# Exclusive-or steps in the top-k threshold search, and the bias mask built on GpSimd

## The chip, the cores and the metric

The kernel runs on the 8 cores of one Trainium2 chip. Every core works on one of the eight batch elements with its own copy of the program; the cores exchange nothing. The metric is the device time of the slowest core in microseconds.

## The reference, cut to what matters

A decoder block of one layer on x of 8 x 2048 x 1024: a state-space branch and a sparse attention branch, merged by gates, and a feed-forward part. The change lies in the attention branch. For every query an index score against every key is computed with four index heads, the 256 highest scores are kept, and attention runs over these keys alone:

```python
def block(args):                       # 128 queries
    visible = key_pos[None, :] <= pos_q[:, None]
    rel = relu(einsum('bqhd,bsd->bqhs', qib, kif))
    iscore = einsum('bqhs,bqh->bqs', rel, wib * w_scale)
    iscore = where(visible[None], iscore, -inf)
    _, idx = lax.top_k(iscore, 256)
    ...
    p = softmax(logits of the chosen keys); o = p @ v
```

## The kernel before, in words

The program is a list of operations that Python writes in one order (`P.pe`, `P.act`, `P.dve`, `P.pool`, `P.dma`); each engine gets its own operations of that list in exactly that order. Every operation names the keys that it reads and writes. A helper turns these into semaphore waits, for two operations of the same engine as well (TensorE alone is excepted): who writes a key waits for its last writer and for the readers since then.

The phases stand one after another with barriers between them: normalisation and first projection, state-space branch, `phase_c` (projections of queries, keys and index), `phase_attn`, merge, output projection, feed-forward. The change touches `phase_attn` alone.

`phase_attn` has 16 query tiles of 128 rows. Tiles 0 and 1 see at most 256 keys and need no search. The other 14 form seven groups k = 0 to 6 of two tiles g = 0, 1 (tile number 2 + 2k + g); a tile sees Sv = 128 (tile + 1) keys, from 384 to 2048. For a group there are three steps:

- `idx` (lines 783 to 805), once per tile: TensorE, ScalarE (Relu) and GpSimd make the scores in pieces of up to 512 keys. GpSimd does per piece four TENSOR_SCALAR (lines 798 and 801, the product with the head's weight) and three TENSOR_TENSOR (line 803, the sum), and one for the causal mask (line 805). The scores `isc[k % 2][g]` have two sets of buffers.
- `topk_group` (lines 807 to 849), all on VectorE, for both tiles together: one count of scores >= 0 per tile (line 813), the sign masks and candidate bits (lines 815 to 821), and 31 steps from bit 30 down to bit 0. A step makes the candidate threshold of both tiles (line 824), counts per tile the scores that reach it (line 826: one pass over the scores with an accumulated sum, and the read of the accumulator), and updates the threshold by three small operations on 128 x 2 numbers (lines 829 to 831). Behind the steps, per tile: mark and count the scores above the threshold (838, 840), mark those equal to it (841), a running sum over these (843), the choice of as many as are missing to 256 (845), the sum of both marks (847), and the additive mask `bias[k % 2][g]` of 0 or -30000 (848).
- `attn` (from line 851), once per tile: TensorE, ScalarE. Line 872 makes the logits, line 876 adds the mask by a matmul, line 878 takes the exponential, line 880 multiplies with the values. It can't begin before its tile's mask is there.

The order of the list, by the last loop of `phase_attn`: `idx` of group 0, `topk_group(0)`, tiles 0 and 1 of `attn`, and then for each k: `idx` of group k+1, `topk_group(k+1)`, `attn` of the two tiles of group k. `cum` (running sum) and `gtb` (marks) exist once. The merge follows `attn` of the last tile behind a barrier.

Of the kernel before, what the change touches and what calls it, by code (L numbers as in the profile page):

```python
# [6 lines left out]
F32 = mybir.dt.float32  # L7
BF16 = mybir.dt.bfloat16
I32 = mybir.dt.int32
AF = mybir.ActivationFunctionType  # L10
ALU = mybir.AluOpType
# [12 lines left out]
NEG = -30000.0  # L24
# [194 lines left out]
def build_nc(dbg=()):  # L219
    nc = bass.Bass("TRN2", target_bir_lowering=False)  # L220
    P = Prog(nc)
# [518 lines left out]
    def phase_attn():  # L740
        S = Region(arena, SCR0, SCR1)
        G = 2
        isc = [[S.take([128, L], F32) for _ in range(G)] for _ in range(2)]
        bias = [[S.take([128, L], BF16) for _ in range(G)] for _ in range(2)]
        cum = S.take([128, L], F32)
        gtb = S.take([128, L], BF16)
# [5 lines left out]
        oh = [S.take([128, 8, 64], BF16) for _ in range(2)]  # L752
        NB_ = 31
        BITS = S.take([128, NB_], I32)
        LOW = S.take([128, NB_], I32)
        CI = S.take([128, 2], I32)
        CB = S.take([128, G, NB_], I32)
        T31 = S.take([128, NB_], I32)
        n0 = S.take([128, G], F32)
        sig_f = S.take([128, G], F32)  # L760
        smask = S.take([128, G], I32)
        nsm = S.take([128, G], I32)
        Pk = S.take([128, G], I32)
        cand = S.take([128, G], I32)
        cnt = S.take([128, G], F32)
        dd = S.take([128, G], F32)
        mm_ = S.take([128, G], I32)
        ngt = S.take([128, G], F32)
        rsel = S.take([128, G], F32)
        ps_s = psall[:, 4 * 512:6 * 512]  # L770
        zrhs = ident4.rearrange("p a b -> p (a b)")
        KSEL = 256
        for j in range(NB_):
            bb = 30 - j
            P.pool(lambda e, j=j, bb=bb: e.memset(BITS[:, j:j + 1], 1 << bb), writes=['BITS'])
            P.pool(lambda e, j=j, bb=bb: e.memset(LOW[:, j:j + 1], (1 << bb) - 1), writes=['LOW'])
        P.pool(lambda e: e.memset(CI[:, 0:1], -2147483648), writes=['CI'])
        P.pool(lambda e: e.memset(CI[:, 1:2], -1), writes=['CI'])

        def tile_of(k, g):  # L780
            return 2 + 2 * k + g
# [25 lines left out]
        def topk_group(k):  # L807
            gp = k % 2
            tiles = [tile_of(k, g) for g in range(G)]
            Svs = [128 * (qt + 1) for qt in tiles]  # L810
            kIs = [('isc', gp, g) for g in range(G)]
            for g in range(G):
                P.dve(lambda e, g=g: e.tensor_scalar(out=gtb[:, 0:Svs[g]], in0=isc[gp][g][:, 0:Svs[g]], scalar1=0.0, scalar2=None, op0=ALU.is_ge, op1=ALU.add, accum_out=n0[:, g:g + 1]),
                      reads=[kIs[g]], writes=['gtb', 'n0'])
            P.dve(lambda e: e.tensor_single_scalar(out=sig_f, in_=n0, scalar=float(KSEL), op=ALU.is_lt), reads=['n0'], writes=['sig_f'])
            P.dve(lambda e: e.tensor_single_scalar(out=smask, in_=sig_f, scalar=-1.0, op=ALU.mult), reads=['sig_f'], writes=['smask'])
            P.dve(lambda e: e.tensor_scalar(out=nsm, in0=smask, scalar1=CI[:, 1:2], scalar2=None, op0=ALU.bitwise_xor), reads=['smask', 'CI'], writes=['nsm'])
            P.dve(lambda e: e.tensor_scalar(out=Pk, in0=smask, scalar1=CI[:, 0:1], scalar2=None, op0=ALU.bitwise_and), reads=['smask', 'CI'], writes=['Pk'])
            for g in range(G):
                P.dve(lambda e, g=g: e.tensor_scalar(out=T31, in0=LOW, scalar1=smask[:, g:g + 1], scalar2=None, op0=ALU.bitwise_and), reads=['LOW', 'smask'], writes=['T31'])  # L820
                P.dve(lambda e, g=g: e.scalar_tensor_tensor(out=CB[:, g, :], in0=BITS, scalar=nsm[:, g:g + 1], in1=T31, op0=ALU.bitwise_and, op1=ALU.bitwise_or),
                      reads=['BITS', 'nsm', 'T31'], writes=['CB'])
            for j in range(NB_):
                P.dve(lambda e, j=j: e.tensor_tensor(out=cand, in0=Pk, in1=CB[:, :, j], op=ALU.bitwise_or), reads=['Pk', 'CB'], writes=['cand'])  # L824
                for g in range(G):
                    P.dve(lambda e, g=g: e.tensor_scalar(out=gtb[:, 0:Svs[g]], in0=isc[gp][g][:, 0:Svs[g]], scalar1=cand[:, g:g + 1].bitcast(F32), scalar2=None,  # L826
                                                         op0=ALU.is_ge, op1=ALU.add, accum_out=cnt[:, g:g + 1]),
                          reads=[kIs[g], 'cand'], writes=['gtb', 'cnt'])
                P.dve(lambda e: e.scalar_tensor_tensor(out=dd, in0=cnt, scalar=float(KSEL), in1=sig_f, op0=ALU.is_ge, op1=ALU.not_equal), reads=['cnt', 'sig_f'], writes=['dd'])  # L829
                P.dve(lambda e: e.tensor_single_scalar(out=mm_, in_=dd, scalar=-1.0, op=ALU.mult), reads=['dd'], writes=['mm'])  # L830
                P.dve(lambda e, j=j: e.scalar_tensor_tensor(out=Pk, in0=mm_, scalar=BITS[:, j:j + 1], in1=Pk, op0=ALU.bitwise_and, op1=ALU.bitwise_or),  # L831
                      reads=['mm', 'BITS', 'Pk'], writes=['Pk'])
            for g in range(G):
                Sv = Svs[g]
                iscb, biasb = isc[gp][g], bias[gp][g]
                kI, kB = kIs[g], ('bias', gp, g)
                thr = Pk[:, g:g + 1].bitcast(F32)
                P.dve(lambda e, Sv=Sv, iscb=iscb, thr=thr, g=g: e.tensor_scalar(out=gtb[:, 0:Sv], in0=iscb[:, 0:Sv], scalar1=thr, scalar2=None, op0=ALU.is_gt, op1=ALU.add, accum_out=ngt[:, g:g + 1]),
                      reads=[kI, 'Pk'], writes=['gtb', 'ngt'])
                P.dve(lambda e, g=g: e.tensor_scalar(out=rsel[:, g:g + 1], in0=ngt[:, g:g + 1], scalar1=-1.0, scalar2=float(KSEL), op0=ALU.mult, op1=ALU.add), reads=['ngt'], writes=['rsel'])  # L840
                P.dve(lambda e, Sv=Sv, iscb=iscb, thr=thr: e.tensor_scalar(out=iscb[:, 0:Sv], in0=iscb[:, 0:Sv], scalar1=thr, scalar2=None, op0=ALU.is_equal),
                      reads=[kI, 'Pk'], writes=[kI])
                P.dve(lambda e, Sv=Sv, iscb=iscb: e.tensor_tensor_scan(out=cum[:, 0:Sv], data0=iscb[:, 0:Sv], data1=iscb[:, 0:Sv], initial=0.0, op0=ALU.add, op1=ALU.max),
                      reads=[kI], writes=['cum'])
                P.dve(lambda e, Sv=Sv, iscb=iscb, g=g: e.scalar_tensor_tensor(out=cum[:, 0:Sv], in0=cum[:, 0:Sv], scalar=rsel[:, g:g + 1], in1=iscb[:, 0:Sv], op0=ALU.is_le, op1=ALU.mult),
                      reads=['cum', 'rsel', kI], writes=['cum'])
                P.dve(lambda e, Sv=Sv: e.tensor_tensor(out=cum[:, 0:Sv], in0=cum[:, 0:Sv], in1=gtb[:, 0:Sv], op=ALU.add), reads=['cum', 'gtb'], writes=['cum'])
                P.dve(lambda e, Sv=Sv, biasb=biasb: e.tensor_scalar(out=biasb[:, 0:Sv], in0=cum[:, 0:Sv], scalar1=-NEG, scalar2=NEG, op0=ALU.mult, op1=ALU.add),  # L848
                      reads=['cum'], writes=[kB])

        def attn(qt):
            b = qt % 2
# [43 lines left out]
        idx(2)  # L896
        idx(3)
        topk_group(0)
        attn(0)
        attn(1)  # L900
        for k in range(NG):
            if k + 1 < NG:
                idx(tile_of(k + 1, 0))
                idx(tile_of(k + 1, 1))
                topk_group(k + 1)
            attn(tile_of(k, 0))
            attn(tile_of(k, 1))
# [8 lines left out]
    if 'stop_s5' not in dbg:  # L916
        phase_c()
        P.barrier()
        phase_attn()
        dump("yaT", yaT, [128, 4, L])  # L920
# [184 lines left out]
```

How the kernel before makes its waits and increments, by code:

```python
        def run(ename, eng):  # L152
            for op in self.ops:
                if op['eng'] != ename:
                    continue
                for (k, v) in op['waits']:
                    if k[0] == 'e':
                        eng.wait_ge(esem[k[1]], semval[(k[1], v)])
                    else:
                        sk = k[1]
                        if self.dma_kind[sk] == 'group':
                            eng.wait_ge(dsem[sk], 16 * len(self.dma_lists[sk]))
                        else:
                            eng.wait_ge(dsem[sk], 16 * v)
                if op['fn'] is None:
                    continue
                inst = op['fn'](eng)
                if op['dma'] is not None:
                    inst.then_inc(dsem[op['dma']], 16)
                elif (ename, op['seq']) in semval:
                    inst.then_inc(esem[ename], 1)
```

## Time and profile before

| what | value |
|---|---|
| median of the 2 runs | 3130.35 us (3109.26 to 3151.44) |
| profiled execution, its own time | 3117.61 us |
| its span, slowest core | 3116.1 us (cores 3097.5 to 3116.1) |
| busy, share of the span | PE 52%, VectorE (DVE) 51%, ScalarE (ACT) 18%, GpSimd (POOL) 19% |
| `phase_attn` | from 945 to 2259 us of the span |

The profile's page gives the busy time of each engine over the whole span, the span in slices, the chain of work that ended last and the costliest groups of instructions. DVE is VectorE, POOL is GpSimd, PE is TensorE, ACT is ScalarE. L826 is line 826 of the kernel. All tiles are views of one big buffer, so that the rows name it `arena` for nearly every operand; the line tells them apart.

### The profile page before, as it was taken

What the parts mean: (1) busy time and instruction counts of PE and PEld (TensorE: products, weight loads), DVE (VectorE), ACT (ScalarE), POOL (GpSimd) and SP (SyncE); (2) the same over time, 40 slices, a digit from 0 to 9 for tenths busy, and PEclk for the clock granted to TensorE, in tenths of its full rate; (3) what the DMA queues carried; (4) which work ended last, traced back from release to release, by engine and by line L of the source; (5) the groups of instructions that cost most, each with busy time, mean ns of one, the idle gap of its engine ahead of it and who ended that gap; (6) DMA issues with size and microseconds to landing.
All of it is one profiled execution on the core that took longest, in us unless ns stands there. A gap on an engine that the chain in (4) does not pass through costs nothing.

```text
span 3116.1 us, 28081 instructions; the slowest of 8 cores (3097.5 to 3116.1 us)
## 1 busy us (share of the span) xinstructions
PE 1615.3 (52%) x8598; PEld 677.2 (22%) x8598; DVE 1590.7 (51%) x2822; ACT 572.4 (18%) x1025; POOL 607.2 (19%) x693
## 2 busy tenths in 40 slices
PE   4124444444583124152441624505559689959986
PEld 2012222222241001010110201101124334424432
DVE  4164444444245788888888888883014251101110
ACT  4000101010243112122230321202212141100100
POOL 0035353534005030404041060000000002200210
PEclk8555555555695555555555555555579899979998
DMA  5100000000100000000000000000050238855863
GB/s 129 12 1 1 1 1 1 1 1 1 27 1 1 1 0 0 1 1 0 1 1 0 1 0 1 0 0 1 0 81 1 48 95 75 80 88 75 75 85 78
DMA packets 133268, 75.08 MB, mean 24 GB/s; under 512 B 105728, under 2 KB 120576, under 8 KB 133120
## 3 DMA queue, kind: packets, MB, share of 16 engines
q0 software_dynamic: 111760, 46.68, 13.2%
q1 hardware_dynamic: 21360, 26.61, 2.9%
q8 instruction: 71, 1.16, 0.2%
q14 instruction: 77, 0.63, 0.1%
HBM read 111.55 MB, written 8.39 MB: 38 GB/s over the span
## 4 chain that ended last, share of the span: by engine, by line
DVE 39%; PE 34%; issue 8%; DMA 7%; ACT 5%; POOL 4%; DVEq 1%; SPq 1%; ACTq 0%; POOLq 0%
DVE arena L826 21%; PE psall L1059 5%; PE psall L1041 4%; PE psall L1044 4%; PE psall L629 4%; DVE arena L413 4%; POOL arena L413 3%; PE psall L589 3%; DMA arena<-w_ffn_down 3%; DVE arena L831 2%; DMA arena<-w_in 2%; PE psall L954 2%; PE psall L948 2%; DVE arena L829 2%; DVE arena L830 2%
## 5 line engine op out<-in xcount | busy, mean ns | idle before, releaser
L826 DVE TENSOR_SCALAR_CACHE_REDUCE arena<-arena 128x384 bf16<-128x384 f32 (+13 forms) x434 | 642.1, 1479 | 56.5 <-DVE arena L824 2.9
L876 PE MATMUL psall<-arena 128*128 128x512 bf16 x270 | 164.3, 608 | 479.1 <-DVE arena L848 479.1
L413 DVE TENSOR_TENSOR arena<-arena 128x512 f32<-128x512 f32 (+10 forms) x351 | 269.8, 797 | 206.2 <-ACT arena L595 103.5
L413 POOL TENSOR_TENSOR arena<-arena 128x512 f32<-128x512 f32 (+8 forms) x208 | 266.7, 1298 | 380.5 <-ACT arena L595 191.8
L878 ACT ACTIVATE arena<-psall 128x1024 bf16<-128x1024 f32 x136 | 139.1, 1023 | 844.8 <-PE psall L876 843.6
L1059 PE MATMUL psall<-arena 128*128 128x512 bf16 x704 | 161.0, 393 | 68.7 <-DMA arena<-w_ffn_down 68.7
L1047 DVE TENSOR_TENSOR arena<-arena,psall 128x512 bf16<-128x512 f32 x88 | 60.5, 687 | 255.4 <-PE psall L1044 255.4
L880 PE MATMUL psall<-arena 128*128 128x65 bf16 x1088 | 81.2, 240 | 186.1 <-ACT arena L878 186.1
L1041 PE MATMUL psall<-arena 128*128 128x512 bf16 x704 | 168.0, 382 | 7.9 <-DMA arena<-w_ffn_gate 7.9
L1044 PE MATMUL psall<-arena 128*128 128x512 bf16 x704 | 167.3, 381 | 0.0
L872 PE MATMUL psall<-arena 64*128 64x512 bf16 x272 | 164.3, 605 | 0.0
L876 PEld LDWEIGHTS psall<-arena 128*128 128x128 bf16 x270 | 28.3, 105 | 597.2 <-issue 597.2
L798 POOL TENSOR_SCALAR arena<-arena 128x512 f32<-128x512 f32 (+3 forms) x38 | 24.3, 639 | 640.4 <-ACT arena L796 636.2
L629 PE MATMUL psall<-arena 128*128 128x128 bf16 x544 | 136.5, 409 | 0.0
L803 POOL TENSOR_TENSOR arena<-arena 128x512 f32<-128x512 f32 (+3 forms) x114 | 128.7, 1129 | 16.9
L794 PE MATMUL psall<-arena 64*128 64x512 bf16 (+3 forms) x152 | 72.4, 541 | 112.9 <-ACT arena L796 105.6
L1061 DVE TENSOR_TENSOR arena<-psall,arena 128x512 f32<-128x512 f32 x32 | 22.1, 692 | 208.3 <-PE psall L1059 208.3
L560 PE MATMUL psall<-arena 128*32 128x128 bf16 x512 | 17.1, 306 | 210.1 <-DVE arena L413 210.1
L1046 ACT ACTIVATE arena<-psall 128x512 f32<-128x512 f32 x88 | 52.5, 597 | 367.4 <-PE psall L1041 367.4
L958 DVE TENSOR_TENSOR arena<-arena,psall 128x512 f32<-128x512 f32 x32 | 22.0, 688 | 188.5 <-ACT arena L956 153.3
L880 PEld LDWEIGHTS psall<-arena 128*128 128x128 bf16 x1088 | 63.3, 126 | 251.4 <-issue 251.4
L589 PE MATMUL psall<-arena 32*128 32x128 bf16 x512 | 108.3, 406 | 0.2 <-issue 0.2
(197 smaller groups left out, 2314.7 us busy)
## 6 DMA issues: line engine op xcount, KB each, us to landing
arena<-x SPq DMA_DIRECT2D x32, 512.0 KB, 3.9
arena<-w_ffn_gate POOLq DMA_DIRECT2D x44, 256.0 KB, 5.2
arena<-w_ffn_up POOLq DMA_DIRECT2D x44, 256.0 KB, 5.4
arena<-w_ffn_down POOLq DMA_DIRECT2D x4, 2816.0 KB, 23.0
y<-arena SPq DMA_DIRECT2D x32, 256.0 KB, 2.0
arena<-w_in POOLq DMA_DIRECT2D x2, 2048.0 KB, 32.7
arena<-w_in POOLq DMA_DIRECT2D x2, 1024.0 KB, 17.0
arena<-w_out POOLq DMA_DIRECT2D x1, 2048.0 KB, 20.4
```

Source lines behind the costliest of these rows:

```text
L413: P.on(eng, lambda e: e.tensor_tensor(out=out, in0=a, in1=b_, op=op), reads=rk, writes=wk)
L589: P.pe(lambda e, sp_=sp_, reg=reg, i=i, WB=WB, ct=ct: e.matmul(psS[:, reg:reg + NM], lhsT=WB[32 * sp_:32 * sp_ + 32, i, :], rhs=uTv[32 * s ...
L629: P.pe(lambda e, j=j, i=i, ct=ct: e.matmul(psY[:, j * NM:(j + 1) * NM], lhsT=KT[:, j - i, :], rhs=uTv[:, ct, i, :], start=False, stop=Fals ...
L803: P.pool(lambda e, c0=c0, c1=c1, w=w, iscb=iscb: e.tensor_tensor(out=iscb[:, c0:c1], in0=iscb[:, c0:c1], in1=tmpi[:, 0:w], op=ALU.add), re ...
L826: P.dve(lambda e, g=g: e.tensor_scalar(out=gtb[:, 0:Svs[g]], in0=isc[gp][g][:, 0:Svs[g]], scalar1=cand[:, g:g + 1].bitcast(F32), scalar2=None,
L872: P.pe(lambda e, half=half, ksl=ksl, qsl=qsl, last=(bsrc is None): e.matmul(ps_s[:, half * 512:(half + 1) * 512], lhsT=kT[:, ksl], rhs=qT[ ...
L876: P.pe(lambda e, half=half, bsrc=bsrc: e.matmul(ps_s[:, half * 512:(half + 1) * 512], lhsT=bsrc, rhs=ident4, start=False, stop=True), read ...
L878: P.act(lambda e, pb=pb: e.activation(out=PT[pb], in_=ps_s, func=AF.Exp, scale=0.125), reads=['ps4', 'ps5'], writes=[('PT', pb)])
L880: P.pe(lambda e, h=h, pb=pb, kt=kt, last=(kt == qt): e.matmul(ps[6 + h // 4][:, (h % 4) * 65:(h % 4) * 65 + 65], lhsT=PT[pb][:, h * 128:(h ...
L1041: P.pe(lambda e, kc=kc, wb=wb, csl=csl, bg=bg: e.matmul(ps[bg], lhsT=Wg[wb][:, kc, :], rhs=xn2T[:, kc, csl], start=(kc == 0), stop=(kc == 7)),
L1044: P.pe(lambda e, kc=kc, wb=wb, csl=csl, bu=bu: e.matmul(ps[bu], lhsT=Wu[wb][:, kc, :], rhs=xn2T[:, kc, csl], start=(kc == 0), stop=(kc == 7)),
L1059: P.pe(lambda e, fc=fc, t8=t8, pb=pb: e.matmul(ps[pb], lhsT=hT[:, fc, t8 * 128:(t8 + 1) * 128], rhs=Wd[:, fc, :], start=(fc == 0), stop=(f ...
```

## The change

The search starts from `Pk` = 0, or all ones where fewer than 256 scores are >= 0, and a step tries `Pk` with one bit flipped; a copy under a predicate takes the candidate over. The sign masks and the tables behind them are gone. The counts write their marks into the tile's `bias` buffer in place of `gtb`, and have a key of their own for each tile. The operations of lines 845 to 848 become four on GpSimd, which are issued where the three stood; a read of the keys `gtb` and `cum` is added to line 838's operation.

```diff
-        LOW = ...; CI = ...; CB = ...; T31 = ...; smask = ...; nsm = ...; mm_ = ...
 for j in range(NB_):
     P.pool(... memset(BITS[:, j:j + 1], 1 << bb), writes=['BITS'])
-    P.pool(... memset(LOW[:, j:j + 1], (1 << bb) - 1), writes=['LOW'])
-P.pool(... memset(CI[:, 0:1], -2147483648)); P.pool(... memset(CI[:, 1:2], -1))
...
 for g in range(G):
-    P.dve(tensor_scalar(out=gtb, in0=isc, 0.0, is_ge, add, accum_out=n0[:, g]), reads=[isc g], writes=['gtb', 'n0'])
+    P.dve(tensor_scalar(out=bias[gp][g], in0=isc, 0.0, is_ge, add, accum_out=n0[:, g]), reads=[isc g], writes=[('n0', g), ('bias', gp, g)])
 P.dve(tensor_single_scalar(out=sig_f, in_=n0, 256, is_lt))
-P.dve(smask = sig_f * -1); P.dve(nsm = smask ^ CI[:, 1:2]); P.dve(Pk = smask & CI[:, 0:1])
-for g in range(G):
-    P.dve(T31 = LOW & smask[:, g]); P.dve(CB[:, g, :] = (BITS & nsm[:, g]) | T31)
+P.dve(Pk = sig_f * -1)
 for j in range(NB_):
-    P.dve(tensor_tensor(out=cand, in0=Pk, in1=CB[:, :, j], bitwise_or))
+    P.dve(tensor_scalar(out=cand, in0=Pk, scalar1=BITS[:, j:j + 1], bitwise_xor))
     for g in range(G):
-        P.dve(tensor_scalar(out=gtb, in0=isc, cand[:, g], is_ge, add, accum_out=cnt[:, g]), writes=['gtb', 'cnt'])
+        P.dve(tensor_scalar(out=bias[gp][g], in0=isc, cand[:, g], is_ge, add, accum_out=cnt[:, g]), writes=[('cnt', g), ('bias', gp, g)])
-    P.dve(scalar_tensor_tensor(out=dd, in0=cnt, 256, in1=sig_f, is_ge, not_equal))
-    P.dve(mm = dd * -1)
-    P.dve(scalar_tensor_tensor(out=Pk, in0=mm, BITS[:, j:j + 1], in1=Pk, bitwise_and, bitwise_or))
+    P.dve(tensor_single_scalar(out=dd, in_=cnt, 256, is_ge))
+    P.dve(copy_predicated(out=Pk, mask=dd.bitcast(I32), data=cand))
 for g in range(G):
     P.dve(tensor_scalar(out=gtb, in0=isc, thr, is_gt, add, accum_out=ngt[:, g]),
-          reads=[isc g, 'Pk'], writes=['gtb', 'ngt'])
+          reads=[isc g, 'Pk', 'gtb', 'cum'], writes=['gtb', 'ngt'])
     ...
-    P.dve(scalar_tensor_tensor(out=cum, in0=cum, rsel[:, g], in1=isc, is_le, mult))
-    P.dve(tensor_tensor(out=cum, in0=cum, in1=gtb, add))
-    P.dve(tensor_scalar(out=bias, in0=cum, 30000, -30000, mult, add))
+    P.pool(tensor_scalar(out=cum, in0=cum, rsel[:, g], 0.0, is_le, add), reads=['cum', 'rsel'], writes=['cum'])
+    P.pool(tensor_tensor(out=cum, in0=cum, in1=isc, mult), reads=['cum', isc g], writes=['cum'])
+    P.pool(tensor_tensor(out=cum, in0=cum, in1=gtb, add), reads=['cum', 'gtb'], writes=['cum'])
+    P.pool(tensor_scalar(out=bias, in0=cum, 30000, -30000, mult, add), reads=['cum'], writes=[('bias', gp, g)])
```

## Rows read from the trace of the kernel before

**Rows 1.** The page: the chain that ended last, by line.
```profile
DVE arena L826 21%; PE psall L1059 5%; PE psall L1041 4%; PE psall L1044 4%; PE psall L629 4%; DVE arena L413 4%; POOL arena L413 3%; PE psall L589 3%; DMA arena<-w_ffn_down 3%; DVE arena L831 2%; DMA arena<-w_in 2%; PE psall L954 2%; PE psall L948 2%; DVE arena L829 2%; DVE arena L830 2%
```

**Rows 2.** VectorE by windows, 31 steps of each group: start:end, length, busy.
```profile
...
1919.36:2105.54 186.18, 163.95 (x248) 0.50 0.00 0
sum 998.68, DVE 845.10; mean DVE 120.73
```

**Rows 3.** VectorE's timeline, the last step of group 6: start, length, line, operation.
```profile
2099.56 0.16 DVE L824 TENSOR_TENSOR arena<-arena 128x2 int32<-128x2 int32 x1
2099.85 2.21 DVE L826 TENSOR_SCALAR_CACHE_REDUCE arena<-arena 128x1920 bf16<-128x1920 f32 x1
2101.98 0.08 DVE L826 DVE_READ_ACCUMULATOR arena<-arena 128x1 f32 x1
2102.19 2.35 DVE L826 TENSOR_SCALAR_CACHE_REDUCE arena<-arena 128x2048 bf16<-128x2048 f32 x1
...
2104.65 0.16 DVE L829 SCALAR_TENSOR_TENSOR arena<-arena 128x2 f32<-128x2 f32 x1
2104.92 0.17 DVE L830 TENSOR_SCALAR arena<-arena 128x2 int32<-128x2 f32 x1
2105.19 0.22 DVE L831 SCALAR_TENSOR_TENSOR arena<-arena 128x2 int32<-128x2 int32 x1
```

**Rows 4.** VectorE's timeline behind these steps, first tile of group 6.
```profile
2107.87 0.15 DVE L840 TENSOR_SCALAR arena<-arena 128x1 f32<-128x1 f32 x1
2107.94 1.21 DVE L841 TENSOR_SCALAR arena<-arena 128x1920 f32<-128x1920 f32 x1
2109.25 4.16 DVE L843 TENSOR_TENSOR_SCAN arena<-arena 128x1920 f32<-128x1920 f32 x1
```

**Rows 5.** GpSimd by windows, from first to last score operation of groups 1 to 6.
```profile
...
1796.82:1856.39 59.57, 51.95 (x58) 0.50 0.00 0
sum 252.49, POOL 218.33; mean POOL 36.39
```

**Rows 6.** Waits in `phase_attn`: who waited for whom, us, times, longest.
```profile
POOL arena L798 <- ACT arena L796: 636.2, 6, 149.2
```

**Rows 7.** VectorE by lines, 945 to 2104 us: busy, mean ns, idle before.
```profile
L826 DVE TENSOR_SCALAR_CACHE_REDUCE arena<-arena 128x384 bf16<-128x384 f32 (+13 forms) x434 | 642.1, 1479 | 56.5 <-DVE arena L824 2.9
L831 DVE SCALAR_TENSOR_TENSOR arena<-arena 128x2 int32<-128x2 int32 x216 | 68.3, 316 | 24.9 <-DVE arena L830 3.2
...
L813 DVE TENSOR_SCALAR_CACHE_REDUCE arena<-arena 128x384 bf16<-128x384 f32 (+13 forms) x14 | 19.8, 1417 | 22.9 <-POOL arena L805 22.1
L845 DVE SCALAR_TENSOR_TENSOR arena<-arena 128x384 f32<-128x384 f32 (+11 forms) x12 | 16.2, 1352 | 1.4
...
L847 DVE TENSOR_TENSOR arena<-arena 128x384 f32<-128x384 f32 (+11 forms) x12 | 15.5, 1292 | 1.2
...
L848 DVE TENSOR_SCALAR arena<-arena 128x384 bf16<-128x384 f32 (+11 forms) x12 | 8.7, 727 | 1.8 <-DVE arena L847 1.4
L821 DVE SCALAR_TENSOR_TENSOR arena<-arena 128x31 int32<-128x31 int32 x14 | 3.5, 251 | 1.5
```

**Rows 8.** GpSimd by lines, each shape apart, whole span.
```profile
L803 POOL TENSOR_TENSOR arena<-arena 128x512 f32<-128x512 f32 x84 | 106.2, 1264 | 12.5
...
L801 POOL TENSOR_SCALAR arena<-arena 128x512 f32<-128x512 f32 x84 | 58.1, 692 | 9.6 <-POOL arena L803 9.6
...
L413 POOL TENSOR_TENSOR arena<-arena 128x512 bf16<-128x512 f32 x32 | 44.6, 1395 | 106.6 <-PE psall L636 101.7 <-POOL arena L413 2.5
...
L803 POOL TENSOR_TENSOR arena<-arena 128x128 f32<-128x128 f32 x9 | 4.1, 454 | 1.3
L801 POOL TENSOR_SCALAR arena<-arena 128x128 f32<-128x128 f32 x9 | 3.4, 372 | 1.0 <-POOL arena L803 1.0
...
L776 POOL MEMSET arena<- 128x1 int32 x31 | 3.0, 98 | 0.7 <-POOL arena L775 0.3
```

**Rows 9.** TensorE's timeline behind the last search: `attn` begins.
```profile
2119.49 0.58 PE L876 MATMUL psall<-arena 128*128 128x512 bf16 x1 [99.20 <-DVE arena L848]
```

More of the change, by code:

```diff
@@ L754, in phase_attn @@
         BITS = S.take([128, NB_], I32)
[L755 to L758, printed above, removed]
         n0 = S.take([128, G], F32)
         sig_f = S.take([128, G], F32)
-        smask = S.take([128, G], I32)
-        nsm = S.take([128, G], I32)
         Pk = S.take([128, G], I32)
@@ L766, in phase_attn @@
         dd = S.take([128, G], F32)
-        mm_ = S.take([128, G], I32)
         ngt = S.take([128, G], F32)
@@ L775, in phase_attn @@
             P.pool(lambda e, j=j, bb=bb: e.memset(BITS[:, j:j + 1], 1 << bb), writes=['BITS'])
-            P.pool(lambda e, j=j, bb=bb: e.memset(LOW[:, j:j + 1], (1 << bb) - 1), writes=['LOW'])
-        P.pool(lambda e: e.memset(CI[:, 0:1], -2147483648), writes=['CI'])
-        P.pool(lambda e: e.memset(CI[:, 1:2], -1), writes=['CI'])
         def tile_of(k, g):
@@ L812, in topk_group @@
             for g in range(G):
[L813 to L816, printed above, removed]
@@ L817, in topk_group @@
-            P.dve(lambda e: e.tensor_scalar(out=nsm, in0=smask, scalar1=CI[:, 1:2], scalar2=None, op0=ALU.bitwise_xor), reads=['smask', 'CI'], writes=['nsm'])
-            P.dve(lambda e: e.tensor_scalar(out=Pk, in0=smask, scalar1=CI[:, 0:1], scalar2=None, op0=ALU.bitwise_and), reads=['smask', 'CI'], writes=['Pk'])
-            for g in range(G):
-                P.dve(lambda e, g=g: e.tensor_scalar(out=T31, in0=LOW, scalar1=smask[:, g:g + 1], scalar2=None, op0=ALU.bitwise_and), reads=['LOW', 'smask'], writes=['T31'])
-                P.dve(lambda e, g=g: e.scalar_tensor_tensor(out=CB[:, g, :], in0=BITS, scalar=nsm[:, g:g + 1], in1=T31, op0=ALU.bitwise_and, op1=ALU.bitwise_or),
-                      reads=['BITS', 'nsm', 'T31'], writes=['CB'])
+                P.dve(lambda e, g=g: e.tensor_scalar(out=bias[gp][g][:, 0:Svs[g]], in0=isc[gp][g][:, 0:Svs[g]], scalar1=0.0, scalar2=None, op0=ALU.is_ge, op1=ALU.add, accum_out=n0[:, g:g + 1]),
+                      reads=[kIs[g]], writes=[('n0', g), ('bias', gp, g)])
@@ L823, in topk_group @@
+            P.dve(lambda e: e.tensor_single_scalar(out=sig_f, in_=n0, scalar=float(KSEL), op=ALU.is_lt), reads=[('n0', g) for g in range(G)], writes=['sig_f'])
+            P.dve(lambda e: e.tensor_single_scalar(out=Pk, in_=sig_f, scalar=-1.0, op=ALU.mult), reads=['sig_f'], writes=['Pk'])
             for j in range(NB_):
-                P.dve(lambda e, j=j: e.tensor_tensor(out=cand, in0=Pk, in1=CB[:, :, j], op=ALU.bitwise_or), reads=['Pk', 'CB'], writes=['cand'])
+                P.dve(lambda e, j=j: e.tensor_scalar(out=cand, in0=Pk, scalar1=BITS[:, j:j + 1], scalar2=None, op0=ALU.bitwise_xor), reads=['Pk', 'BITS'], writes=['cand'])
@@ L825, in topk_group @@
                 for g in range(G):
-                    P.dve(lambda e, g=g: e.tensor_scalar(out=gtb[:, 0:Svs[g]], in0=isc[gp][g][:, 0:Svs[g]], scalar1=cand[:, g:g + 1].bitcast(F32), scalar2=None,
+                    P.dve(lambda e, g=g: e.tensor_scalar(out=bias[gp][g][:, 0:Svs[g]], in0=isc[gp][g][:, 0:Svs[g]], scalar1=cand[:, g:g + 1].bitcast(F32), scalar2=None,
                                                          op0=ALU.is_ge, op1=ALU.add, accum_out=cnt[:, g:g + 1]),
-                          reads=[kIs[g], 'cand'], writes=['gtb', 'cnt'])
@@ L829, in topk_group @@
[L829 to L832, printed above, removed]
+                          reads=[kIs[g], 'cand'], writes=[('cnt', g), ('bias', gp, g)])
@@ L833, in topk_group @@
+                P.dve(lambda e: e.tensor_single_scalar(out=dd, in_=cnt, scalar=float(KSEL), op=ALU.is_ge), reads=[('cnt', g) for g in range(G)], writes=['dd'])
+                P.dve(lambda e: e.copy_predicated(out=Pk, mask=dd.bitcast(I32), data=cand), reads=['dd', 'cand', 'Pk'], writes=['Pk'])
             for g in range(G):
@@ L838, in topk_group @@
                 P.dve(lambda e, Sv=Sv, iscb=iscb, thr=thr, g=g: e.tensor_scalar(out=gtb[:, 0:Sv], in0=iscb[:, 0:Sv], scalar1=thr, scalar2=None, op0=ALU.is_gt, op1=ALU.add, accum_out=ngt[:, g:g + 1]),
-                      reads=[kI, 'Pk'], writes=['gtb', 'ngt'])
+                      reads=[kI, 'Pk', 'gtb', 'cum'], writes=['gtb', 'ngt'])
                 P.dve(lambda e, g=g: e.tensor_scalar(out=rsel[:, g:g + 1], in0=ngt[:, g:g + 1], scalar1=-1.0, scalar2=float(KSEL), op0=ALU.mult, op1=ALU.add), reads=['ngt'], writes=['rsel'])
@@ L844, in topk_group @@
                       reads=[kI], writes=['cum'])
[L845 to L849, printed above, removed]
+                P.pool(lambda e, Sv=Sv, g=g: e.tensor_scalar(out=cum[:, 0:Sv], in0=cum[:, 0:Sv], scalar1=rsel[:, g:g + 1], scalar2=0.0, op0=ALU.is_le, op1=ALU.add),
+                       reads=['cum', 'rsel'], writes=['cum'])
+                P.pool(lambda e, Sv=Sv, iscb=iscb: e.tensor_tensor(out=cum[:, 0:Sv], in0=cum[:, 0:Sv], in1=iscb[:, 0:Sv], op=ALU.mult), reads=['cum', kI], writes=['cum'])
+                P.pool(lambda e, Sv=Sv: e.tensor_tensor(out=cum[:, 0:Sv], in0=cum[:, 0:Sv], in1=gtb[:, 0:Sv], op=ALU.add), reads=['cum', 'gtb'], writes=['cum'])
+                P.pool(lambda e, Sv=Sv, biasb=biasb: e.tensor_scalar(out=biasb[:, 0:Sv], in0=cum[:, 0:Sv], scalar1=-NEG, scalar2=NEG, op0=ALU.mult, op1=ALU.add),
+                       reads=['cum'], writes=[kB])
         def attn(qt):
```

## The prediction

> **What bounds the kernel now.** I read the chain that ended last first. Its largest single line is 826, the counting passes of the search, with a fifth of the span, and lines 829 to 831 are in it too [rows 1]; so in `phase_attn` VectorE sets the end. Next the windows: the 31 steps of the seven groups take 998.7 us together, the last group's 186.2 us [rows 2]. Then the lines of VectorE: line 813, which opens a group, was idle 22.9 us in all, 22.1 of it behind GpSimd's line 805 [rows 7]; that is the wait for group 0's scores, and the other six groups begin with no wait. Their scores, 252.5 us of GpSimd's time (59.6 us for group 6) [rows 5], are made while VectorE searches the group before. GpSimd itself waits 636 us in six waits for ScalarE to deliver the first piece [rows 6], since TensorE and ScalarE have `attn` of an earlier group ahead of it. So scores and `attn` lie beside the search; what is added to VectorE's chain moves the end one for one, up to the last `attn`, which starts when the mask is there [rows 9].
>
> **The change part by part.** All times are for the profiled execution: 3117.6 us, of which 3116.1 are the span and 1.5 lie around it, which I leave as they are. It lies 12.7 us under the median of the two runs, well inside their distance of 42 us, so I add nothing for that.
>
> *Scores behind the mask build, the term that decides.* GpSimd takes its operations in list order: `idx` of group k, the four operations for each tile of group k, `idx` of group k+1. The first of the four needs the running sum of group k, so it waits until VectorE has finished the 31 steps; queued behind it is all of `idx` of group k+1, and the next search waits for that. Before, these scores were made during the search of group k; now they can only begin when it is over. With two score buffers free this is an order, not a lack of room. The price is the whole of rows 5: +252.5 us for groups 1 to 6. TensorE and ScalarE have the first piece ready by then, and the windows of rows 5 start with GpSimd's first operation, so nothing is counted twice; GpSimd is busy 218.3 of the 252.5 us, hence the pace is its own.
>
> *The mask build.* GpSimd's TENSOR_SCALAR took 372 ns for 128 and 692 ns for 512 elements, TENSOR_TENSOR 454 and 1264 ns [rows 8]: 265 ns + 0.833 ns per element, and 184 ns + 2.109 ns. Dependent operations stand 0.15 us apart (12.5 us before 84 of line 803). For a tile of S keys three operations, up to the last write of `cum`, are 0.93 us + 5.05 ns S, all four 1.35 us + 5.885 ns S. Tile 1's line 838 now reads `cum` and waits for the third operation of tile 0; the next scores wait for all four of tile 1. Over groups 0 to 5 S sums to 6144 (tile 0) and 6912 (tile 1): 6 x 0.93 + 31.0 = 36.6 and 6 x 1.35 + 40.7 = 48.8, and four hand-overs of 0.15 us per group 3.6: 89.0 us. VectorE loses twelve each of lines 845, 847 and 848: 16.2 + 15.5 + 8.7 busy and 4.4 idle, 44.8 us [rows 7]. Net +44.2. Not shown are a compare on GpSimd, a bf16 input and a bf16 result together. The nearest row with a bf16 result took 1395 against 1264 ns [rows 8], a tenth more; I take the f32 prices. Bounds: all four operations at the single-input rate (33 us less), or half as much again (45 us more).
>
> *The last group.* Its mask decides when the last two tiles of `attn` begin. Before, the running sum ended at 2113.41 [rows 4] and TensorE began at 2119.49 [rows 9]: 6.1 us. Now 1.35 + 11.3 for S = 1920, and two hand-overs, 12.95: +6.9. The second tile's mask is then some 20 us later, under the first tile's `attn`.
>
> *A step of the search.* Undisturbed [rows 3]: candidate to count 0.29, count to count 2.34 for a pass of 2.21, then 2.46, 0.27, 0.27 and 0.32. Gone is line 830's step, 0.27. The exclusive-or takes a number per partition, as line 831 does (0.22), where line 824 took 0.16: -0.06. The compare costs like line 830, 0.01 more than line 829. A copy under a predicate is not in the trace; its nearest row, with three operands of 128 x 2 numbers, is line 831, which it replaces: 0. Its ends are 0.16 and the 0.25 of line 821 [rows 3, 7]. The second count no longer waits for the first; what that gives has its bounds in no gain and in 0.21, since line 841, which does not need line 840, starts 0.08 us before its end [rows 4]; I take the 0.13 that the gap is. Sum 0.27 + 0.13 - 0.06 - 0.01 = 0.33 us, times 217 steps: -72 us, with ends of 0.14 (-30) and 0.52 (-113).
>
> The Trainium skill (VectorE: DVE Perf Modes, The DRAIN you can't avoid) says that a semaphore after each VectorE operation costs nothing extra against one at the end. By it the 0.13 is no gain and the sum 28 us higher. Rows 3 and 4 differ here: with the wait the second starts 0.13 us behind the end, without one before it.
>
> *Disturbance.* The counts sum to 642.1 us [rows 7]; with 1.39 us a step for the rest (rows 3: 5.95 less 2.21 and 2.35) 217 steps make 943.7 us, and rows 2 has 998.7. Group 6, with no GpSimd beside it, has 1.7 us over 31 x 5.95; seven times that is 12, and the other 43 us are steps stretched while GpSimd made scores: line 831 took 0.316 us on average [rows 7] and 0.22 alone [rows 3]. GpSimd now rests during the steps: -43 (bounds 0 and -43).
>
> *Small things.* Six mask operations less per group, about 0.28 each with their gap (line 821 took 0.25 [rows 7]): 7 x 1.7 = -11.9. From group 1 on, the first tile's opening count lies under the second tile's scores: nearly half of 19.8 us [rows 7], -9. 33 memsets of 98 ns [rows 8], which GpSimd did ahead of the first scores, with their gaps: -3.6.
>
> **Sum:** 252.5 + 44.2 + 6.9 - 72 - 43 - 11.9 - 9 - 3.6 = +164 us; 3117.6 + 164 = 3282 us. `attn` doesn't become the bound: TensorE and ScalarE do `attn` of group k-1 beside the search of group k, and in all of `phase_attn` had six waits' worth of slack ahead of GpSimd [rows 6], over 100 us a group on average.
>
> **Rivals.**
> 1. *The scores stay beside the search.* If GpSimd made the scores of k+1 before the mask of k, the 252.5 would stay hidden, the disturbance would remain, and the opening counts too: 44.2 + 6.9 - 72 - 11.9 - 3.6 = -36, 3081 us, not slower. For it: GpSimd is 80% idle over the span, and was done with the scores long before the search ended. Against: the list order, and nothing reorders it. It decides by how much of the 252.5 is exposed: at 88 us the change is neutral.
> 2. *The mask builds are hidden as well*, under the next search: 3117.6 - 44.8 + 6.9 - 72 - 11.9 - 3.6 = 2992 us, faster. For it: VectorE loses work. Against: `cum` and `gtb` exist once, and tile 1 waits for tile 0's build. The Trainium skill (Perfetto Trace Analysis, Optimizing Scalar/DVE Operations) says that with VectorE saturated, moving work to ScalarE or even GpSimd can make sense; by that rule it would go this way.
> 3. *The steps get no cheaper*, since the copy under a predicate costs what the removed operation and wait gave: +72, 3354 us. For it: no row shows that operation. Against: everything on 128 x 2 numbers took 0.16 to 0.22 us [rows 3].
> 4. *GpSimd's four are half as dear again*: +45 and +6 for the last group, 3333 us. For it: mixed types. Against: a tenth in the nearest row.
>
> **How the numbers follow.** My forecast has 0.82, rivals 1 and 2 0.04 and 0.02, 3 and 4 0.06 each. The forecast's own ends: 33 us and 41 us less, 45 and 42 more, which hardly come together; with some room for the runs' spread I give 3212 to 3352, which takes in rival 4 and falls just short of 3. A measurement of this kernel can tell about 2% from no change, 63 us; 3282 is 4.8% over the median. Slower by more than 2% needs some 164 of the 252.5 us exposed: forecast, 3 and 4, 0.94. Within 2%: rival 1, 0.04. Faster: rival 2, 0.02.
>
> **What would show it.** Right: line 813 idle behind GpSimd's line 805 in all groups, 250 us and more; gaps on VectorE of some 29 to 72 us between two searches with GpSimd busy in them; GpSimd idle during the steps, and line 826's steps even, near 5.6 us in the last group; tile 1's line 838 waiting up to 11 us. Wrong: GpSimd's score operations inside a search's steps (rival 1); steps of 5.9 us or more (rival 3); GpSimd's two-input operations well over 4.2 us for 1920 elements (rival 4).

## The result and the profile after

The changed kernel took 3285.0 us at the median of 11 executions against 3118.3 us of 10 for the kernel before. Three of the 11 (3329 us and more) and one of the 10 (3225 us) were slow executions, which either kernel has now and then, and the ratio leaves these out: 1.0519, 95% interval 1.0473 to 1.0565. It is slower by 5%; the forecast was 3282 us. The profiled execution took 3278.5 us, 160.9 more than that of before.

The page's chain by line, and the waits in `phase_attn` (who waited for whom, us in all, times, longest). Lines have moved: 803 is the opening count (813 before), 808 to 814 the step (824 to 831), 820 the marks (838), 825 the running sum (843), 827 to 831 GpSimd's four, 788 to 795 GpSimd's scores (798 to 805), 859 the mask's matmul (876).

```profile
DVE arena L810 19%; PE psall L1042 5%; PE psall L1024 4%; PE psall L1027 4%; PE psall L629 4%; DVE arena L413 4%; POOL arena L793 4%; POOL arena L413 3%; PE psall L589 3%; DMA arena<-w_ffn_down 3%; POOL arena L791 2%; PE psall L937 2%; DMA arena<-w_in 2%; POOL arena L827 2%; PE psall L931 2%
```
```profile
POOL arena L827 <- DVE arena L825: 933.2, 14, 181.9
...
DVE arena L803 <- POOL arena L795: 332.1, 14, 45.7
...
DVE arena L820 <- POOL arena L830: 68.0, 7, 15.4
```

GpSimd's scores (793, 791) are now in the chain, where [rows 1] had none. GpSimd waits in 14 places for VectorE's running sum, 933 us in all, where it had waited for ScalarE [rows 6]; and VectorE waits for GpSimd, 332 us ahead of the opening counts and 68 us ahead of the second tile's marks. Only the 22 us for group 0 were there before [rows 7].

GpSimd's timeline at the end of group 5 shows the queue (start, length; idle before in brackets):

```profile
2008.08 6.30 POOL L827 TENSOR_SCALAR arena<-arena 128x1792 f32<-128x1792 f32 x1 [6.02 <-DVE arena L825]
2014.54 3.95 POOL L829 TENSOR_TENSOR arena<-arena 128x1792 f32<-128x1792 f32 x1
2018.63 3.57 POOL L830 TENSOR_TENSOR arena<-arena 128x1792 f32<-128x1792 f32 x1
2022.37 1.68 POOL L831 TENSOR_SCALAR arena<-arena 128x1792 bf16<-128x1792 f32 x1 [0.17 <-POOL arena L830]
2024.03 0.69 POOL L788 TENSOR_SCALAR arena<-arena 128x512 f32<-128x512 f32 x1
```

The first score operation of group 6 starts as the mask's last operation ends. GpSimd's windows over the scores of groups 1 to 6 have the old length [rows 5], and TensorE begins `attn` of the last group later (scan end 2265.55 us, from the row of line 825 below):

```profile
2024.03:2083.79 59.76, 51.87 (x59) 0.50 0.00 1
sum 252.71, POOL 218.00; mean POOL 36.33
```
```profile
2282.88 0.58 PE L859 MATMUL psall<-arena 128*128 128x512 bf16 x1 [89.19 <-POOL arena L831]
```

The 31 steps of each group by windows, and the last step of group 6 on VectorE's timeline with what follows, against [rows 2] and [rows 3]:

```profile
2086.94:2257.67 170.73, 156.51 (x217) 0.50 0.00 0
sum 847.84, DVE 748.43; mean DVE 106.92
```
```profile
2252.16 0.23 DVE L808 TENSOR_SCALAR arena<-arena 128x2 int32<-128x2 int32 x1
2252.52 2.21 DVE L810 TENSOR_SCALAR_CACHE_REDUCE arena<-arena 128x1920 bf16<-128x1920 f32 x1
2254.65 0.08 DVE L810 DVE_READ_ACCUMULATOR arena<-arena 128x1 f32 x1
2254.65 2.34 DVE L810 TENSOR_SCALAR_CACHE_REDUCE arena<-arena 128x2048 bf16<-128x2048 f32 x1
...
2257.11 0.17 DVE L813 TENSOR_SCALAR arena<-arena 128x2 f32<-128x2 f32 x1
2257.38 0.17 DVE L814 COPY_PREDICATED arena<-arena 128x2 int32<-128x2 int32 x1
...
2261.39 4.16 DVE L825 TENSOR_TENSOR_SCAN arena<-arena 128x1920 f32<-128x1920 f32 x1
```

The steps give back 998.68 - 847.84 = 150.8 us. A step of the last group takes 170.73 / 31 = 5.51 us with its pauses, where it had taken 186.18 / 31 = 6.01. The second count starts with the first's accumulator read, 2.13 us behind the first, where it had been 2.34.

### The profile page after: what moved, and what is told of

Read it like the earlier page. It is cut to its first block, busy times and chain, and to the rows that moved or that the text cites. A ratio compares the mean times of both kernels' runs of the same rounds, so it can differ in the third digit from the quotient of the medians.

```text
span 3276.9 us, 27200 instructions; the slowest of 8 cores (3261.1 to 3276.9 us)
## 1 busy us (share of the span) xinstructions
PE 1590.1 (49%) x8477; PEld 676.4 (21%) x8598; DVE 1434.6 (44%) x2521; ACT 572.9 (17%) x1025; POOL 755.0 (23%) x716
## 4 chain that ended last, share of the span: by engine, by line
DVE 32%; PE 32%; POOL 14%; issue 8%; DMA 7%; ACT 5%; DVEq 1%; SPq 1%; POOLq 0%; another core or an unknown queue 0%; ACTq 0%
DVE arena L810 19%; PE psall L1042 5%; PE psall L1024 4%; PE psall L1027 4%; PE psall L629 4%; DVE arena L413 4%; POOL arena L793 4%; POOL arena L413 3%; PE psall L589 3%; DMA arena<-w_ffn_down 3%; POOL arena L791 2%; PE psall L937 2%; DMA arena<-w_in 2%; POOL arena L827 2%; PE psall L931 2%
## 5 line engine op out<-in xcount | busy, mean ns | idle before, releaser
L827 POOL TENSOR_SCALAR arena<-arena 128x384 f32<-128x384 f32 (+13 forms) x14 | 61.1, 4366 | 933.2 <-DVE arena L825 933.2
L786 ACT ACTIVATE arena<-psall 128x512 f32<-128x512 f32 (+3 forms) x152 | 80.1, 544 | 686.3 <-POOL arena L788 577.5
L1042 PE MATMUL psall<-arena 128*128 128x512 bf16 x690 | 160.5, 394 | 68.2 <-DMA arena<-w_ffn_down 67.5
L859 PE MATMUL psall<-arena 128*128 128x512 bf16 x243 | 148.0, 609 | 89.2 <-POOL arena L831 89.2
L1024 PE MATMUL psall<-arena 128*128 128x512 bf16 x690 | 166.6, 382 | 9.1 <-DMA arena<-w_ffn_gate 8.4
L1027 PE MATMUL psall<-arena 128*128 128x512 bf16 x690 | 165.8, 381 | 0.7
L803 DVE TENSOR_SCALAR_CACHE_REDUCE arena<-arena 128x384 bf16<-128x384 f32 (+13 forms) x14 | 19.9, 1420 | 332.1 <-POOL arena L795 332.1
L784 PEld LDWEIGHTS psall<-arena 64*128 64x128 bf16 x152 | 15.6, 106 | 705.1 <-issue 705.1
L863 PEld LDWEIGHTS psall<-arena 128*128 128x128 bf16 x1088 | 63.2, 126 | 271.3 <-issue 271.3
L1014 POOL DMA_DIRECT2D arena<-w_ffn_gate x44 | 38.5, 876 | 338.3 <-PE psall L1024 237.5
```

The lines of the kernel that those rows point to most:

```text
L827: P.pool(lambda e, Sv=Sv, g=g: e.tensor_scalar(out=cum[:, 0:Sv], in0=cum[:, 0:Sv], scalar1=rsel[:, g:g + 1], scalar2=0.0, op0=ALU.is_le, o ...
L859: P.pe(lambda e, half=half, bsrc=bsrc: e.matmul(ps_s[:, half * 512:(half + 1) * 512], lhsT=bsrc, rhs=ident4, start=False, stop=True), read ...
L863: P.pe(lambda e, h=h, pb=pb, kt=kt, last=(kt == qt): e.matmul(ps[6 + h // 4][:, (h % 4) * 65:(h % 4) * 65 + 65], lhsT=PT[pb][:, h * 128:(h ...
L1024: P.pe(lambda e, kc=kc, wb=wb, csl=csl, bg=bg: e.matmul(ps[bg], lhsT=Wg[wb][:, kc, :], rhs=xn2T[:, kc, csl], start=(kc == 0), stop=(kc == 7)),
L1027: P.pe(lambda e, kc=kc, wb=wb, csl=csl, bu=bu: e.matmul(ps[bu], lhsT=Wu[wb][:, kc, :], rhs=xn2T[:, kc, csl], start=(kc == 0), stop=(kc == 7)),
L1042: P.pe(lambda e, fc=fc, t8=t8, pb=pb: e.matmul(ps[pb], lhsT=hT[:, fc, t8 * 128:(t8 + 1) * 128], rhs=Wd[:, fc, :], start=(fc == 0), stop=(f ...
```

## The experiments

Two theories: by the *order* theory the loss comes from the place of the mask build in GpSimd's list, ahead of the next group's scores; by the *price* theory from the build being slow on GpSimd.

**One copy behind the search, in the kernel before.** The order alone, with no build on GpSimd.

```diff
+ P.pool(tensor_copy(out=ptiny, in_=rsel), reads=['rsel', ('bias', gp, 0), ('bias', gp, 1)], writes=['ptiny'])   # end of topk_group
```


> The kernel before with one GpSimd copy of 128 x 2 numbers behind each group's search, which waits for the mask; nothing else is moved. Theory (order): it holds the next group's scores back just as the build does: +253 - 43 - 10 and one copy of some 0.2 us a group, 3118 + 201 = 3319 us, 3295 to 3340. Rival (price): there is no build on GpSimd, so nothing is lost: 3118 us, within 10 us.

Measured: 3314.1 us, against 3116.0 for the kernel before on the same chip. The waits, the last small operation of a step and the sum of the windows over the 31 steps of each group, taken as in [rows 2], in this run (lines are one higher than before: 832 stands for 831, 814 for the opening count 813, 806 for 805; 851 is the copy, 849 the mask):

```profile
POOL arena L851 <- DVE arena L849: 1114.4, 7, 219.4
...
DVE arena L814 <- POOL arena L806: 269.2, 14, 29.5
```
```profile
L832 DVE SCALAR_TENSOR_TENSOR arena<-arena 128x2 int32<-128x2 int32 x217 | 47.9, 221 | 25.0 <-DVE arena L831 3.2
```
```profile
sum 953.72, DVE 800.18; mean DVE 114.31
```

A copy of two columns costs 198 us, because it waits and the scores are queued behind it. The opening counts wait 269 us for the scores. The steps are undisturbed: the last small operation takes 221 ns on average, where [rows 7] had 316 beside the scores, and the steps together take 953.7 us for 998.7 [rows 2]. Price alone is out; the order does most of the damage.

**Scores one group earlier, in the changed kernel.** The build stays on GpSimd, with its price.

```diff
-    if k + 1 < NG: idx(k + 1, 0); idx(k + 1, 1); topk_group(k + 1)
+    if k + 1 < NG:
+        if k + 2 < NG: idx(k + 2, 0); idx(k + 2, 1)
+        topk_group(k + 1)          # idx of group 1 stands ahead of topk_group(0)
```


> The changed kernel with the scores of a group issued one group earlier, so that GpSimd's list has scores of k+1, mask build of k, scores of k+2. Theory (order): the 253 us of scores lie beside the search again, and the second tile's build (65 us over six groups) lies under the next search too; given back are about 10 us of opening counts and 30 to 50 us of small operations stretched beside GpSimd. 3278 - 253 - 65 + 10 + 40 = 3010 us, 2980 to 3050, faster than before by 3%. Rival (price): the build's slowness is what costs, and the order matters little: no more than 65 us come back, 3215 us or more.

Measured: 3037.1 us, ratio to the kernel before 0.9724 (0.9652 to 0.9795). The order makes the same work 248 us faster than the changed kernel and faster than the kernel before. It came 27 us above the 3010 that I had written; waits, VectorE's lines and the sum of the steps' windows show why:

```profile
DVE arena L820 <- POOL arena L830: 67.9, 7, 15.3
...
DVE arena L803 <- POOL arena L795: 21.7, 2, 14.4
```
```profile
L808 DVE TENSOR_SCALAR arena<-arena 128x2 int32<-128x2 int32 x217 | 87.3, 402 | 23.7 <-DVE arena L814 1.0
L813 DVE TENSOR_SCALAR arena<-arena 128x2 f32<-128x2 f32 x217 | 54.9, 253 | 23.8 <-DVE arena L810 0.9
```
```profile
sum 909.96, DVE 810.75; mean DVE 115.82
```

The wait for the scores is that of group 0 again (21.7 us). But GpSimd now works beside the steps, with the build too, and the exclusive-or takes 402 ns on average for 228 undisturbed. The steps take 62 us more than the changed kernel's 847.8, where I had put 40; that is most of the 27. In the timelines of VectorE and GpSimd at the start of group 6 an operation on two columns ends when GpSimd's does:

```profile
1841.10 2.13 DVE L805 TENSOR_SCALAR arena<-arena 128x2 f32<-128x2 f32 x1
...
1843.61 3.73 DVE L808 TENSOR_SCALAR arena<-arena 128x2 int32<-128x2 int32 x1
1847.47 2.21 DVE L810 TENSOR_SCALAR_CACHE_REDUCE arena<-arena 128x1920 bf16<-128x1920 f32 x1
```
```profile
1836.91 6.30 POOL L827 TENSOR_SCALAR arena<-arena 128x1792 f32<-128x1792 f32 x1 [6.02 <-DVE arena L825]
1843.36 3.96 POOL L829 TENSOR_TENSOR arena<-arena 128x1792 f32<-128x1792 f32 x1
1847.46 3.59 POOL L830 TENSOR_TENSOR arena<-arena 128x1792 f32<-128x1792 f32 x1
```

Line 805 ends at 1843.23 and line 827 at 1843.21; line 808 at 1847.34 and line 829 at 1847.32; each time GpSimd's operation had begun first. The counting pass beside line 830 keeps its 2.21 us. The Trainium skill (SBUF — State Buffer, Who interferes with whom) describes such an exclusive hold of ports that VectorE and GpSimd share; these rows agree for the small operations.

**The new search alone**, with the mask on VectorE and the old order.

```diff
- P.pool(...) x4                     # lines 827 to 831
+ P.dve(scalar_tensor_tensor(...)); P.dve(tensor_tensor(...)); P.dve(tensor_scalar(...))   # lines 845 to 848 of before
```


> The new search with the mask built on VectorE as before, old order. Theory: each of the 217 steps is 0.47 us shorter (5.48 against 5.95 us in the last group), 102 us, the masks' setup 12 us and the memsets 4 us: 3118 - 118 = 3000 us, 2985 to 3015; the disturbance of the steps beside the scores stays. Rival: the shorter steps of the changed kernel come mostly from GpSimd's rest, so that here under 60 us are gained: 3060 us or more.

Measured: 3004.1 us, ratio 0.9634 (0.9542 to 0.9725). The search is worth 3.7% by itself. The steps' windows show where it comes from:

```profile
sum 893.91, DVE 795.93; mean DVE 113.70
```

That is 104.8 us less than [rows 2], with GpSimd's scores beside the steps as before; the shorter steps don't come from GpSimd's rest.

**The offload alone**, with the old search.

```diff
- P.dve(...) x3                      # lines 845 to 848
+ P.pool(...) x4; 'gtb', 'cum' added to the reads of line 838
```


> The old search with the mask built on GpSimd. Theory: scores behind the build +253, build of 118 us for 45 us on VectorE +73, last group +11, undisturbed steps -43, opening counts -10: 3118 + 284 = 3402 us, 3380 to 3420. Rival (price): build alone, +84 with the disturbance kept: 3202 us.

Measured: 3416.5 us, 300 us over the kernel before. That is the time of cores 0 and 1; the other six took 3364 to 3391. The two parts add up within such a difference: +300 and -112 make +188, where the whole has +167 at the median.

**The wait between the two counts put back**, in the changed kernel.

```diff
- writes=[('cnt', g), ('bias', gp, g)]
+ writes=['cnt', ('cnt', g), ('bias', gp, g)]
```


> The changed kernel with one key shared by both tiles' counts again, so that the second count of a step waits for the first; the operations are the same. Theory: the step is 0.21 us longer (count to count 2.34 for 2.13 us in the last group), 217 x 0.21 = +46 us: 3278 + 46 = 3324 us. Rival: a wait between two operations of one engine costs nothing: 2.13 us and 3278 us as without it.

Measured: 3332.5 us. VectorE's timeline in the last group:

```profile
2289.78 2.21 DVE L810 TENSOR_SCALAR_CACHE_REDUCE arena<-arena 128x1920 bf16<-128x1920 f32 x1
2291.91 0.08 DVE L810 DVE_READ_ACCUMULATOR arena<-arena 128x1 f32 x1
2292.12 2.35 DVE L810 TENSOR_SCALAR_CACHE_REDUCE arena<-arena 128x2048 bf16<-128x2048 f32 x1
```

2.34 us from count to count again. The wait costs 0.21 us a step here, 46 us in all. The steps' windows confirm it, 894.3 us for 847.8; the single time is 47.5 over the changed kernel's median and 54 over its profiled execution.

```profile
sum 894.33, DVE 767.18; mean DVE 109.60
```

The sentence of the Trainium skill (VectorE: DVE Perf Modes, The DRAIN you can't avoid) by which I had weighed 28 us was measured there on a chain of eight copies, which no run here repeats; between these two counting passes a semaphore is not free.

**The compare on GpSimd taken out**, in the changed kernel.

```diff
- P.pool(tensor_scalar(out=cum, in0=cum, rsel[:, g], 0.0, is_le, add))
+ P.pool(tensor_scalar(out=cum, in0=cum, rsel[:, g], 1.0e-6, mult, mult))
```


> The changed kernel with the compare in GpSimd's first mask operation replaced by a product (is_le, add by mult, mult with 1e-6); the choice of as many equal scores as are missing to 256 is left out. Theory: the compare is what makes line 827 dear (6.73 us for 1920 elements), a product takes 1.86 us as in the score operations: 2.5 ns per element less, 13056 elements over groups 0 to 5 and 1920 at the end, 38 us: 3278 - 38 = 3240 us. Rival: it is the number per partition or the operation in place that is dear: 6.7 us and 3278 us as before.

Measured: 3251.6 us, 12 above the expected 3240. That is the time of core 2; the other seven cores took 3208 to 3239, against 3261 to 3277 of the changed kernel, so the total alone can't tell 38 us; the rows can. GpSimd by lines, and VectorE's waits:

```profile
L827 POOL TENSOR_SCALAR arena<-arena 128x1920 f32<-128x1920 f32 x1 | 1.9, 1864 | 181.9 <-DVE arena L825 181.9
```
```profile
DVE arena L803 <- POOL arena L795: 314.6, 14, 41.2
...
DVE arena L820 <- POOL arena L830: 47.5, 7, 10.5
```

The product takes 1.86 us where the compare took 6.73 (row of line 827 further below), still with a number per partition and in place, and VectorE's two waits are 362.1 us for 400.1: the expected 38. The edit changes the second operation too, from add to mult; but the scores' operations with mult and add lie on the same line as these 1.86 us (692 ns for 512 elements [rows 8]), so it is the compare. It is the dear part of the build, but these are 38 of 400 us.

**Order and a split build, and order with the build on VectorE.** Two versions that the above points to.

```diff
  # both: scores one group earlier, new search
- P.pool(is_le, add); P.pool(mult)
+ P.dve(scalar_tensor_tensor(is_le, mult))      # split: sum and scaling stay on GpSimd; the other: all three on VectorE
```


> Scores one group earlier as in the order run, and of the mask build the compare and product as one operation on VectorE, sum and scaling on GpSimd. Theory: tile 1 waits for one GpSimd operation in place of three (some 17 us for 68 over the seven groups), VectorE has 21 us of line 827 more: 3037 - 51 + 21 = 3007 us, and some 10 us less disturbance: 2990 to 3010. Rival: the disturbance of VectorE's small operations by GpSimd eats the gain: 3030 or more.

> Scores one group earlier, the mask built on VectorE, the new search. Theory (order): with no build on GpSimd the scores were hidden in either order, so the place of the scores is worth nothing by itself: 3004 us as in the run of the new search alone, within 20. Rival: the earlier place is a gain of its own, which then explains part of the order run: 2970 or less.

Measured: 2996.9 us, ratio 0.9637 (0.9595 to 0.9679), and 3003.1 us, ratio 0.9633 (0.9610 to 0.9657). In the split, the wait of the second tile's marks for the first tile's build fell from 67.9 to 18.4 us. Both, and the new search alone, are the same within their intervals: the scores' earlier place is worth nothing by itself that these runs could tell, and with the scores beside the search it hardly matters whether sum and scaling are on GpSimd or on VectorE. All four operations on GpSimd, as in the order run, still cost some 33 us (3037.1 for 3004.1).

## Why the prediction was right

Term by term, from the rows of both profiled executions:

| term | forecast | measured |
|---|---|---|
| scores behind the build | +252.5 | +252.7 (windows) |
| build, groups 0 to 5 | +89.0 - 44.8 = +44.2 | +73.0 (below) |
| last group's mask | +6.9 | 17.33 - 6.08 = +11.3 |
| steps and disturbance | -72 - 43 = -115 | 847.84 - 998.68 = -150.8 |
| masks, opening counts, memsets | -24.5 | not taken apart; the rest is -25.3 |
| sum | +164 | +160.9 |

*Scores behind the build.* Right to 0.2 us. That all of it is exposed, VectorE's waits show: 332.1 us ahead of the opening counts, less 21.8 for group 0, are 310, and the scores' 252.7 and the 65.2 below make 318, less some 8 for the first tiles' counts that run under the second tiles' scores. It is shown to be the order by the one copy, which costs 198 us with no build at all, and by the earlier scores, which bring 248 us back, the second tile's build included.

*The build* was mis-sized. The waits from the first tile's running sum to the second tile's marks are 52.6 us over groups 0 to 5 and those from the second tile's running sum to the first score 65.2, by windows between those instants:

```profile
sum 52.60, PE 0.00 PEld 0.00 DVE 0.01 ACT 0.00 POOL 49.08; mean PE 0.00 PEld 0.00 DVE 0.00 ACT 0.00 POOL 8.18
```
```profile
sum 65.20, PE 0.00 PEld 0.00 DVE 0.02 ACT 0.00 POOL 61.45; mean PE 0.00 PEld 0.00 DVE 0.00 ACT 0.00 POOL 10.24
```

117.8 for 89.0 us; less VectorE's 44.8 that is +73.0. The wait of the second tile's marks reaches 15.4 us, where my sign said up to 11. GpSimd's four for the first tile of group 6:

```profile
2265.72 6.73 POOL L827 TENSOR_SCALAR arena<-arena 128x1920 f32<-128x1920 f32 x1 [181.92 <-DVE arena L825]
2272.59 4.22 POOL L829 TENSOR_TENSOR arena<-arena 128x1920 f32<-128x1920 f32 x1
2276.96 3.81 POOL L830 TENSOR_TENSOR arena<-arena 128x1920 f32<-128x1920 f32 x1
2280.94 1.79 POOL L831 TENSOR_SCALAR arena<-arena 128x1920 bf16<-128x1920 f32 x1 [0.17 <-POOL arena L830]
```

I priced the compare like the products of the score lines, and it is 6.73 us for 1920 elements where that gives 1.86. The other three held or were cheaper: 4.22 us for the product (my line gives 4.23), 3.81 for the sum with a bf16 input, 1.79 for the scaling to bf16. So rival 4 was half right, for one operation of the four and another reason than mixed types.

*The steps* were mis-sized the other way. The two counts gave 0.21 us, the far end of what I had bounded, where I took the 0.13 of the gap; the copy under a predicate takes 0.16 us, not 0.22. With line 830's 0.27 gone and the exclusive-or at 0.23, 0.07 dearer, a step is 0.27 + 0.21 + 0.06 - 0.07 = 0.47 us shorter, 102 us for 72. The ends that I had given, 0.14 and 0.52, don't come out of my own bounds: these make 0.17 and 0.47, and the upper one is what was measured. Rival 3 is out.

*The disturbance.* The forecast of 43 us stands: in the run with one copy the four small operations were 95, 58, 41 and 13 ns shorter on average than before, 0.207 x 217 = 45 us, with the steps' own operations unchanged, and its windows say the same, 998.7 - 953.7 = 45.0. The new search then has 953.7 - 847.8 = 105.9 of the 150.8; some 4 us beyond the 102 I have not taken apart.

The two wrong sizes, +33 for the builds with the last group's and -36 for the steps, cancel by luck; the total is closer than its parts deserve. Rival 1 (scores stay beside the search) was the right alternative to name: the run that makes it true gives 3037 us where I had 3081, with the shorter steps and the second tile's build hidden as well. Rival 2 comes nearest in the split version, 2997 us for 2992, by another way: the waits for `cum` were made short, not removed, VectorE kept part of the mask, and the steps gave more. That the two numbers lie close is chance.

## What to carry to other kernels

Before work is moved to another engine, look at what that engine has next in its list and who waits for that: here the wait of the moved operations, not their length, cost most: 248 us came back when the same operations stood behind the next group's scores, and some 33 us over the mask on VectorE stayed. Simplify and move in separate steps; the simplification was worth 3.7% and the move hid it. A key shared by two buffers that don't depend on each other makes a wait that can be had back by naming them apart.

## What the runs showed of the hardware that was not expected

- A compare with a number per partition on GpSimd took 6.73 us for 128 x 1920 f32, a product in its place 1.86.
- GpSimd's sum of an f32 and a bf16 input took 3.81 us for 1920 elements, a product of two f32 inputs 4.22.
- A wait between two counting passes on VectorE cost 0.21 us, not only the 0.13 us of the visible gap: without it the second pass starts with the first's accumulator read.
- A VectorE operation on 128 x 2 numbers can last until GpSimd's operation beside it ends (3.73 us in place of 0.23), while the counting passes keep their time.
